# Where and when the weights are turned to bf16: conversions of five up units, stores of three units and the load of the masks are moved

### Which function is being tuned?

```python
def trunk_layer(x, ...):
    qa, ka, va, hq, hf, hi, hg, ga, gb = split_columns(x @ w_in_l)
    o_attn, attn_state = attn_fn(qa, ka, va)          # window 128, 16 meta tokens, sinks
    q, k, v, log_f = hgrn_gates(hq, hf, hi, lb)
    o_hg, hg_state = hgrn_fn(q, k, v, log_f)
    o_hg = rms_norm(o_hg, norm_g_l) * jax.nn.silu(hg)
    merged = jax.nn.sigmoid(ga) * o_attn + jax.nn.sigmoid(gb) * o_hg
    x = layer_norm(DEEPNORM_ALPHA * x + merged @ w_out_l, ln1_g_l, ln1_b_l)
    ffn_out, conv_state = conv_ffn(x, conv_buf, w_up_l, conv_w_l, conv_b_l, w_down_l)
    x = layer_norm(DEEPNORM_ALPHA * x + ffn_out, ln2_g_l, ln2_b_l)
```

### What was edited?

Units F, F+1 and KV are no longer stored in pass 0; pass 1 casts them from `W` again and stores them then. The ten half conversions were issued in pairs at F+1, KV, F+2, F+3 and Q of pass 1; now each is issued alone, at GA+1, GB, HG+1, GB+1, O, O+1 of pass 1 and KV, F, Q, Q+1 of pass 2 (which `ORDER` mixes among pass 1's output stage), and each converted unit has a semaphore of its own. The masks are loaded at Q+1 of pass 0, not at KV. Several semaphores are merged (`row_mid`, `den`, `conv0`), with the same waits.

```diff
 CONVERTED = list(range(U_UP, U_UP + 10, 2))
-CONVERT = dict(zip([(1, ("unit", u)) for u in (U_F + 1, U_KV, U_F + 2, U_F + 3, U_Q)], CONVERTED))
-CAST = {(0, u) for u in range(U_HG)} | {(1, u) for u in range(U_HG, NU_W) if u not in CONVERTED}
+CONVERT = dict(zip([(1, ("unit", U_GA + 1)), (1, ("unit", U_GB)), (1, ("unit", U_HG + 1)), (1, ("unit", U_GB + 1)), (1, ("unit", U_O)), (2, ("unit", U_KV)),
+                    (1, ("unit", U_O + 1)), (2, ("unit", U_F)), (2, ("unit", U_Q)), (2, ("unit", U_Q + 1))], [(u, half) for u in CONVERTED for half in range(2)]))
+UNSTORED = {(0, u) for u in (U_F, U_F + 1, U_KV)}
+CAST = {(0, u) for u in range(U_HG)} | {(1, u) for u in (U_F, U_F + 1, U_KV)} | {(1, u) for u in range(U_HG, NU_W) if u not in CONVERTED}
+STORED = CAST - UNSTORED
...
 # GpSimd's queue
-                    if before in CAST:
-                        pool.wait_ge(*G[f"wst{n}"].at(before[1]))
+                    if before in STORED:
+                        pool.wait_ge(*G[f"wst{n}"].at(*before))
...
-                    if st == 0 and s[1] == U_KV:
+                    if st == 0 and s[1] == U_Q + 1:
                         pool.dma_start(out=masks[:], in_=masks_d[:, :, :]).then_inc(*G["c_masks"].dma())
                     if st == 0 and s[1] == U_Q + 1:
                         load_x(1)
...
                     if (st, s) in CONVERT:
-                        u = CONVERT[st, s]
+                        u, half = CONVERT[st, s]
                         sig, key = W_DONE.get(UNITS[INDEX[st, s[1]] - 1], (G["v"], ()))
                         pool.wait_ge(*sig.at(*key))
-                        for half in range(2):
-                            cs = slice(2048 * half, 2048 * half + 2048)
-                            pool.dma_start(out=Wb_d[u][:, cs], in_=W_d[u][:, cs]).then_inc(*G["wc"].dma(u, half))
+                        cs = slice(2048 * half, 2048 * half + 2048)
+                        pool.dma_start(out=Wb_d[u][:, cs], in_=W_d[u][:, cs]).then_inc(*G[f"wc{CONVERTED.index(u)}"].dma(half))
...
 # SyncE's queue
-                if st == 1 and (0, u) in CAST:
-                    sp.wait_ge(*G[f"wst{SLOT[0, u]}"].at(u))
+                if st == 1 and (0, u) in STORED:
+                    sp.wait_ge(*G[f"wst{SLOT[0, u]}"].at(0, u))
                 elif st == 1:
-                    sp.wait_ge(*G["wc"].at(CONVERTED[-1], 1))
+                    sp.wait_ge(*G[f"wc{CONVERTED.index(u)}"].at(1))
...
-                        sp.wait_ge(*G[f"w{n}"].at(st, u))
-                        sp.dma_start(out=Wb_d[u], in_=wbuf[n][:].rearrange("p k c -> p (k c)")).then_inc(*G[f"wst{n}"].dma(u))
+                        if (st, u) in STORED:
+                            sp.wait_ge(*G[f"w{n}"].at(st, u))
+                            sp.dma_start(out=Wb_d[u], in_=wbuf[n][:].rearrange("p k c -> p (k c)")).then_inc(*G[f"wst{n}"].dma(st, u))
```

More of the change, by code:

```diff
@@ L791, in sample_attend @@
                 bo = fill(RING_T, ("sav", k), G["oaT"], k)
-                bd = fill(RING_T, ("sden", k), G["recs"], k)
+                bd = fill(RING_T, ("sden", k), G["den"], "s", k)
                 pe.wait_ge(*G["eSm"].at(k, "new"))
@@ L1250, in ln_stats @@
                 for hh in range(2):
-                    dve.bn_stats(out=stat6[n][:, hh, :], in_=src[:, hh * 512:(hh + 1) * 512]).then_inc(*G["ln_bn"].up(which, st, j, hh))
-                dve.wait_ge(*G["ln_bn"].at(which, st, j, 1))
+                    dve.bn_stats(out=stat6[n][:, hh, :], in_=src[:, hh * 512:(hh + 1) * 512]).then_inc(*G["row_mid"].up("bn", which, st, j, hh))
+                dve.wait_ge(*G["row_mid"].at("bn", which, st, j, 1))
                 dve.bn_aggr(out=mv[n][:], in_=stat6[n][:].rearrange("p a s -> p (a s)")).then_inc(*G["ln_mv"].up(which, st, j))
@@ L1257, in ln_center @@
                 dve.wait_ge(*G["ln_mv"].at(which, st, j))
-                dve.scalar_tensor_tensor(out=src, in0=src, scalar=mv[n][:, 0:1], in1=lnp[:, gi, :], op0=ALU.subtract, op1=ALU.mult).then_inc(*G["ln_xg"].up(which, st, j))
+                dve.scalar_tensor_tensor(out=src, in0=src, scalar=mv[n][:, 0:1], in1=lnp[:, gi, :], op0=ALU.subtract, op1=ALU.mult).then_inc(*G["row_mid"].up("xg", which, st, j))
             def ln_scale(which, st, j, src, gi, out=None):
                 n = XTN[st, j] % 2
-                dve.wait_ge(*G["ln_xg"].at(which, st, j))
+                dve.wait_ge(*G["row_mid"].at("xg", which, st, j))
                 if which == "ln1":
@@ L1294, in project @@
                     if h == 0 and st == 1:
-                        dve.wait_ge(*G["wst3"].at(U_HI))
+                        dve.wait_ge(*G["wst3"].at(0, U_HI))
                     if h == 0 and st == SSTATE + 1:
@@ L1370, in mix @@
                         dve.wait_ge(*G["av"].at(*ITEMS[ITEM[st, j, k] - 2]))
-                    dve.reciprocal(out=rden[n][:], in_=o[:, :, 64]).then_inc(*G["rden"].up(st, j, k))
-                    dve.wait_ge(*G["rden"].at(st, j, k))
+                    dve.reciprocal(out=rden[n][:], in_=o[:, :, 64]).then_inc(*G["den"].up(st, j, k))
+                    dve.wait_ge(*G["den"].at(st, j, k))
                     dve.tensor_tensor(out=t["om"][:, row(st, j), 512 * p:512 * p + 512].rearrange("p (h c d) -> p h c d", h=2, d=64)[:, :, 2 * cc:2 * cc + 2, :],
@@ L1411, in mix @@
                         dve.wait_ge(*G["oaT"].at(k - 2))
-                    dve.reciprocal(out=recs[k % 2], in_=pb[bank("sden", k)][:, :]).then_inc(*G["recs"].up(k))
-                    dve.wait_ge(*G["recs"].at(k))
+                    dve.reciprocal(out=recs[k % 2], in_=pb[bank("sden", k)][:, :]).then_inc(*G["den"].up("s", k))
+                    dve.wait_ge(*G["den"].at("s", k))
                     dve.tensor_tensor(out=oaT[:, 4 * k:4 * k + 4, :].rearrange("p c (b t) -> p b c t", t=8),
@@ L1445, in output @@
                     dve.wait_ge(*G["rsd"].at(st, j))
-                    dve.scalar_tensor_tensor(out=x1, in0=x1, scalar=rsd[j if st else 4][:], in1=late("G", st, j), op0=ALU.mult, op1=ALU.mult).then_inc(*G["mrg2"].up(st, j))
-                    dve.wait_ge(*G["mrg2"].at(st, j))
+                    dve.scalar_tensor_tensor(out=x1, in0=x1, scalar=rsd[j if st else 4][:], in1=late("G", st, j), op0=ALU.mult, op1=ALU.mult).then_inc(*G["row_mid"].up("mrg", st, j))
+                    dve.wait_ge(*G["row_mid"].at("mrg", st, j))
                     if XTN[st, j] > 1:
@@ L1479, in output @@
                             dve.wait_ge(*G["cst"].at())
-                        dve.tensor_copy(out=u[:, :, 0:2], in_=cst[:, m, :, :]).then_inc(*G["halo_in"].up(st, m))
+                        dve.tensor_copy(out=u[:, :, 0:2], in_=cst[:, m, :, :]).then_inc(*G["conv0"].up("in", st, m))
                         dve.tensor_copy(out=cso[:, m, :, :], in_=u[:, :, 8:10]).then_inc(*G["halo_out"].up(st, m))
@@ L1487, in output @@
                             dve.wait_ge(*G["uhalo0"].at(m))
-                        dve.tensor_copy(out=u[:, 0:2], in_=uhalo[:, m, :]).then_inc(*G["halo_in"].up(st, m))
-                        dve.wait_ge(*G["halo_in"].at(st, m))
+                        dve.tensor_copy(out=u[:, 0:2], in_=uhalo[:, m, :]).then_inc(*G["conv0"].up("in", st, m))
+                        dve.wait_ge(*G["conv0"].at("in", st, m))
                         dve.tensor_copy(out=uhalo[:, m, :], in_=u[:, 512:514]).then_inc(*G["halo_out"].up(st, m))
@@ L1492, in output @@
                         co = t["ct"][m % 2][:]
-                    dve.wait_ge(*G["halo_in"].at(st, m))
+                    dve.wait_ge(*G["conv0"].at("in", st, m))
                     dve.wait_ge(*G["ct"].at(st, m))
-                    dve.scalar_tensor_tensor(out=co, in0=u1, scalar=cw[:, m, 1:2], in1=co, op0=ALU.mult, op1=ALU.add).then_inc(*G["conv1"].up(st, m))
-                    dve.wait_ge(*G["conv1"].at(st, m))
+                    dve.scalar_tensor_tensor(out=co, in0=u1, scalar=cw[:, m, 1:2], in1=co, op0=ALU.mult, op1=ALU.add).then_inc(*G["conv0"].up("mid", st, m))
+                    dve.wait_ge(*G["conv0"].at("mid", st, m))
                     dve.scalar_tensor_tensor(out=co, in0=u0, scalar=cw[:, m, 0:1], in1=co, op0=ALU.mult, op1=ALU.add).then_inc(*G["conv"].up(st, m))
@@ L1663, in load @@
                 sp.wait_ge(*sig.at(*key))
-                if before in CAST:
-                    sp.wait_ge(*G[f"wst{n}"].at(before[1]))
-                if st == 1 and (0, u) in CAST:
-                    sp.wait_ge(*G[f"wst{SLOT[0, u]}"].at(u))
+                if before in STORED:
+                    sp.wait_ge(*G[f"wst{n}"].at(*before))
+                if st == 1 and (0, u) in STORED:
+                    sp.wait_ge(*G[f"wst{SLOT[0, u]}"].at(0, u))
                 elif st == 1:
-                    sp.wait_ge(*G["wc"].at(CONVERTED[-1], 1))
-                elif st == 2 and (1, u) in CAST:
-                    sp.wait_ge(*G[f"wst{SLOT[1, u]}"].at(u))
+                    sp.wait_ge(*G[f"wc{CONVERTED.index(u)}"].at(1))
+                elif st == 2 and (1, u) in STORED:
```

(3 more changed lines are left out.)

### Where does the old version spend its time?

How to read it: one execution, slowest core, us unless ns; L and a number is a source line. 1 busy time by engine, 2 the same in 40 slices (tenths; PEclk the granted TensorE clock), 3 DMA queues, 4 the chain that set the end, 5 groups by cost and what they waited for, 6 DMA issues and landing times.

```text
span 1463.7 us, 27035 instructions; the slowest of 8 cores (1446.6 to 1463.7 us)
## 1 busy us (share of the span) xinstructions
PE 1263.6 (86%) x8436; PEld 628.8 (43%) x8436; DVE 973.1 (66%) x1954; ACT 762.3 (52%) x1346; POOL 189.4 (13%) x238
## 2 busy tenths in 40 slices
PE   3868679988999898778997998978999997977996
PEld 2534334444444444434443444444555443433442
DVE  1645645677566677766895786776886675885745
ACT  1555546735755347537554457528655436634530
POOL 1230211100000221021341220000000120000001
PEclk9999799999999999989999999999999999988998
DMA  9999799795589993454887453333333457333442
GB/s 145 222 204 220 138 181 219 174 242 166 142 231 191 228 256 136 148 186 144 252 263 217 158 166 125 119 138 120 126 135 126 144 128 211 110 115 122 145 148 112
DMA packets 63242, 247.01 MB, mean 169 GB/s; under 512 B 5232, under 2 KB 25968, under 8 KB 40384
## 3 DMA queue, kind: packets, MB, share of 16 engines
q1 hardware_dynamic: 51616, 200.88, 42.0%
q0 software_dynamic: 11488, 44.40, 20.5%
HBM read 237.87 MB, written 60.97 MB: 204 GB/s over the span
## 4 chain that ended last, share of the span: by engine, by line
PE 53%; DMA 16%; DVE 13%; issue 8%; ACT 7%; POOL 1%; DVEq 1%; SPq 0%; ACTq 0%; POOLq 0%
PE pb L652 27%; PE pb L659 14%; DMA sb_wbuf<-Wb 7%; PE pb L983 6%; DMA sb_wbuf<-W 5%; DVE sb_stat L1251 2%; DMA Wb<-sb_wbuf 2%; DMA hs<-sp_bufA 1%; DVE sb_S L1399 1%; PE pb L669 1%; ACT L1184 1%; PE pb L696 1%; ACT sb_tg L1094 1%; DVE sb_xe L1361 1%; PE pb L700 1%
## 5 line engine op out<-in xcount | busy, mean ns | idle before, releaser
L652 PE MATMUL pb<-sp_ke,sb_wbuf 128*128 128x512 bf16 x1408 | 319.6, 381 | 9.5 <-DMA sb_wbuf<-Wb 4.4
L652 PEld LDWEIGHTS pb<-sp_ke,sb_wbuf 128*128 128x128 bf16 x1408 | 133.7, 98 | 160.9 <-issue 15.2
L659 PE MATMUL pb<-sb_wbuf,sp_xTb 128*128 128x512 bf16 (+1 forms) x576 | 133.1, 378 | 8.5 <-DVE sp_bufA L1456 3.9
L659 PE MATMUL pb<-sb_wbuf,sb_xTb 128*128 128x512 bf16 (+1 forms) x576 | 131.8, 379 | 9.9 <-DMA sb_wbuf<-Wb 6.6
L1217 ACT ACTIVATE sp_rg<-pb 128x512 f32<-128x512 f32 x88 | 52.5, 597 | 131.4 <-PE pb L652 127.7
L1094 ACT ACTIVATE sb_tg<-pb 128x512 f32<-128x512 f32 x108 | 64.2, 595 | 98.8 <-PE pb L659 94.9
L983 PE MATMUL pb<-sb_wbuf,sb_xe 128*128 128x512 bf16 x448 | 99.3, 379 | 6.4 <-DMA sb_wbuf<-W 4.7
L659 PE MATMUL pb<-sb_wbuf,sp_kb 128*128 128x512 bf16 x352 | 89.3, 401 | 14.2 <-ACT sp_kb L1178 11.9
L652 PE MATMUL pb<-sb_xTb,sb_wbuf 128*128 128x512 bf16 x384 | 94.4, 399 | 8.2 <-ACT sp_bufA L1137 2.5
L1361 DVE TENSOR_TENSOR sb_xe<-sb_xe,sb_masks 128x512 bf16<-128x512 bf16 x136 | 55.4, 423 | 68.9 <-ACT sb_xe L1125 66.4
L652 PE MATMUL pb<-sp_xTb,sb_wbuf 128*128 128x512 bf16 x352 | 81.5, 383 | 7.7 <-DMA sb_wbuf<-Wb 4.2
(11 more groups left out here) (284 smaller groups left out, 2225.6 us busy)
## 6 DMA issues: line engine op xcount, KB each, us to landing
sb_wbuf<-Wb SPq DMA_DIRECT2D x113, 1024.0 KB, 5.5
Wb<-sb_wbuf SPq DMA_DIRECT2D x27, 1024.0 KB, 11.4
sb_wbuf<-W POOLq DMA_DIRECT2D x26, 1024.0 KB, 14.2
sb_xe<-xtok SPq DMA_DIRECT2D x34, 256.0 KB, 5.0
y<-sp_x SPq DMA_DIRECT2D x16, 512.0 KB, 3.1
Wb<-W POOLq DMA_DIRECT2D x10, 512.0 KB, 15.5
sp_bufA<-s SPq DMA_DIRECT2D x10, 512.0 KB, 5.5
hs<-sp_bufA SPq DMA_DIRECT2D x10, 512.0 KB, 5.7
```

The lines of the kernel that those rows point to most:

```text
L652: ins = pe.matmul(pb[b][:, 0:n], lhsT=w[:, k, c4 * 128:(c4 + 1) * 128], rhs=rhs(k), start=(k == 0), stop=(k == 7))
L659: ins = pe.matmul(pb[b][0:m, a:512], lhsT=lhs(k), rhs=w[:, k, a:512], start=(k == 0), stop=(k == 7))
```

### How fast was the old version?

| what | value |
|---|---|
| time, median of 3 (lowest, highest) | 1460.72 us (1459.68, 1477.01) |
| profiled execution: its own time, its span | 1464.92 us, 1463.7 us |
| spans of the cores | 1446.6 to 1463.7 us |
| busy PE, DVE, ACT, POOL | 1263.6, 973.1, 762.3, 189.4 us |
| cast loads into buffers, median from issue to landing | 14.2 us (x26) |
| stores to `Wb` | 11.4 us (x27) |
| loads from `Wb` | 5.5 us (x113) |
| conversions `Wb` from `W`, half a unit each | 15.5 us (x10) |

### What was predicted before the run?

It took the shared DMA engines as the limit until about 400 us, TensorE after. Gains of 15 to 16 us, less 1 or 2 and 3 us of waits, left about 11 us net: 1450 us, range 1436 to 1464.

### Did it help?

New time over old: 1.0103, so slower.

The kernel became slower: 1475.07 us median of 22 runs, beside 1460.89 us for the kernel before in the same comparisons. The ratio is 1.0103, 95% interval 1.0086 to 1.0119, so some 15 us (0.0103 x 1460.89). The forecast was 1450 us, in a range of 1436 to 1464.

What follows compares the result with a forecast made beforehand.

Steps and rivals of the forecast that it cites:

- Three stores and a reload wait leave the first pass: 9 to 10 us.: First pass, first 60 us: three stores fewer, reloads wait for no store; TensorE's 15.8 us idle shrinks by 9 to 10.
- Conversions leave the stretch of 130 to 225 us, and the wait of 6.6 us at 220 us goes: 6 us.: Second pass: five conversions, 34 us of DMA time, leave 130 to 225 us; TensorE's 6.63 us wait goes, gaining some 6.
- The second pass's repeated casts and the late masks cost 1 or 2 us.: From about 85 us: three units recast and stored, masks and tokens behind a cast load; 1 or 2 us new waits.
- Five halves, 17 us of DMA time, meet full engines: 3 us of waits.: Gate stage: five half conversions, 17 us, meet the gates' cast loads and stores with little room; 3 us of waits.
- In the other case, conversions push the weight loads and repeated casts delay the second pass: 1473 us.: Gates and second pass's start: 17 + 11 us lost against 16 us gained gives 1473 us; no separate chance given.

### Why was the prediction wrong?

The main cause of the slowdown is three half conversions (0.5 MB each) that the change issues at 290, 305 and 313 us, among the last gate units. They share the DMA engines with the store of the unit HG+1, which went from 14.8 to 31.1 us. The third pass's KV weights go into that buffer, so their load started 15 us later, and TensorE stood idle 16.2 us instead of 2.7 us (the slowest core of each profile; 14.5 instead of 1.0 us as a mean of the cores). With these three issued earlier in the pass and the other seven where the change puts them, the mean wait was 2.4 us and the kernel took 1.0047 of the time before (1.0015 to 1.0080). With all ten conversions put back and all else of the change kept, the kernel took 1.0016 of the time before (interval 0.9995 to 1.0037); with the conversions alone moved, 1.0119 (1.0070 to 1.0167). The change as a whole took 1.0103.

**"Three stores and a reload wait leave the first pass: 9 to 10 us."** The mechanism was right: TensorE's waits for a DMA up to 130 us fell from 35.1 to 22.0 us, 13 us, as a mean of the cores. The step that failed is that they would come off the time. Waits for ScalarE and VectorE rose from 11.4 to 20.0 us in the same stretch, and TensorE's matmul number 600, at 130 us, starts only 5.1 us earlier. In the kernel with these parts of the change and the conversions at their old places, a lead of 4.7 us there had become a lag of 0.4 us at matmul 1680, at 282 us: its waits for a DMA between 130 and 240 us were 17.6 us instead of 6.7, as the KV weights, now cast again, came while the conversions ran. The forecast took the shared DMA engines for the limit up to 400 us; between 130 and 240 us the kernel before waited 19.1 us for ScalarE and VectorE and 6.7 us for a DMA.

**"Conversions leave the stretch of 130 to 225 us, and the wait of 6.6 us at 220 us goes: 6 us."** The wait went. On core 7 the matmul that had waited started at 213.24 us instead of 220.31, but TensorE then waited 3.87 us for ScalarE and 3.23 us for VectorE, and at 233.3 us it was where it had been at 233.5 us before. ScalarE and VectorE were still at the recurrence's gates; the weights had been late in the shadow of that. With the conversions alone moved the gain at matmul 1680 was 3.4 us, 2.4 of it there at matmul 600 already, where I had put 6; with all of the change it was 4.5 us, where I had put some 14.

**"The second pass's repeated casts and the late masks cost 1 or 2 us."** No run measured the repeated casts by themselves. The recast KV made TensorE wait 6.4 to 11.1 us on the eight cores, until 144 to 149 us, but part of it replaced a wait for ScalarE at about 160 us, which fell from 9.1 to 10.2 us before to 4.7 to 5.8 us. Stores, repeated casts and masks of the change together, with the conversions at their old places, cost 2.3 us net of what they gain, with zero inside the interval; the forecast had some 8 us of gain for them. With the masks alone early again the ratio was 1.0113, no better than the change.

**"Five halves, 17 us of DMA time, meet full engines: 3 us of waits."** This step failed by 10 us and more: the mean wait rose by 13.5 us. I priced the conversions by their DMA time, 17 us, against mean DMA shares of stretches of 40 us. What counted was the one transfer that something waits for. The trace of before showed it: a store that landed at 311.1 us, the buffer free at 312.7 us, a load of 10.9 us, TensorE idle 2.7 us for it. With 1.6 us of slack the store's delay of 16.3 us moved the start of the load by 14.8 us. As a mean of the cores TensorE came to this place 3.7 us earlier and left it 9.8 us later.

**"In the other case, conversions push the weight loads and repeated casts delay the second pass: 1473 us."** The time was nearly that, in part by luck. The first half of its reason was right, though it was one load and not each that was pushed; for the second half nothing was seen: the change started its gates ahead, and what it kept beside the conversions cost 2.3 us, with zero inside the interval. Its 17 us deserved to be set against the one chain almost without slack, and a much larger chance.

### What carries over to other kernels?

Before background transfers are moved into a stretch, look in the chain of waits for the store or load there that already ends a wait, and add the new transfers to that one's time from issue to landing; the mean DMA share did not show it (0.98 before and 1.01 after, from 280 to 320 us). Where a reload waits for a store, a delay of the store beyond its slack reaches the engine whole: 16.3 us of delay, 1.6 us of slack, 13.5 us of idle time more, though the reload itself was 1.4 us faster. Time that is won early is not won until it has come through the stretches behind it; compare the start of one matmul behind the stretch in both traces.

### What did the runs show of the hardware that was not expected?

The delay was not alike on the two cores of a pair. The stores issued between 290 and 307 us took, in the kernel after, 31.5 and 21.2 us on cores 0 and 1, 21.8 and 32.6 on 2 and 3, 21.4 and 30.4 on 4 and 5, 22.1 and 31.9 on 6 and 7 (medians). In the kernel before all eight were between 12.3 and 16.2 us. The core with the slow store was the one of its pair that ended later: 1467.5 and 1451.0, 1448.8 and 1463.7, 1451.1 and 1467.6, 1461.9 and 1471.0 us. That is not all the store's doing: before, with the stores alike, the cores of a pair ended 8.7 to 15.5 us apart too. At the start of the third pass's KV they were 2.5 to 5.1 us apart before and 6.7 to 9.8 us after. Since the slowest core is the metric, what the later core of a pair pays counts in full. The Trainium skill, "HBM Reference", section "Specifications (TRN2)", has the two cores of a pair share the bandwidth of one HBM domain. That the cores come in pairs here agrees with it; no run here took the other core away, so the cause of the unequal split stays open.

After the 16.2 us without work TensorE's first eight matmuls took 3.57 us, where the same eight took 2.96 us after 2.7 us without work before and eight such matmuls elsewhere 1.89 us. The granted clock was 0.79 over the stretch of 320 to 360 us on core 7, where it was 0.96 on core 2 before: the idle time costs a little more than itself.
